# Expert 0's weights in twelve pieces behind the weight units of a hybrid encoder layer

## The chip, the core and the metric

The kernel runs on one core of one Trainium2 chip. The metric is the device time of one execution in microseconds. Of a profiled execution the page also gives the span, from its first to its last instruction. Five engines matter: TensorE (PE in the rows; PEld is its weight load), VectorE (DVE), ScalarE (ACT), GpSimd (POOL) and SyncE (SP), which here only issues transfers and waits. Transfers run on 16 DMA engines that all queues share.

## What is computed

One layer of a streaming encoder for 256 prompt rows, 64 sample rows and 16 meta rows of width 1024, in fp32. Cut to what matters here:

```python
q, k, v, xr, gr, gl = project_in(z, w_in, b_gate, pos)
attn = prompt_attention(q, k, v, sinks)          # sink_attention for the sample rows
rnn, conv_new, h_new = rglru_branch(xr, gr, ...)
g = sigmoid(gl)
mix = (g_attn * (attn @ w_pa) + g_rnn * (rnn @ w_pr)) @ w_o
z = layer_norm(ALPHA * z + mix)
for e in range(16):                               # top-1 group, top-2 experts in it
    h = silu(z @ w_gate[e]) * (z @ w_up[e])
    y = y + combine[:, e:e + 1] * (h @ w_down[e])
out = layer_norm(ALPHA * z + y)
```

Each expert has three matrices of 2 MB: w_gate and w_up (1024 x 512) and w_down (512 x 1024).

## The kernel before

The program has two parts that follow each other: the mixer (projections, attention, recurrence, merge, output projection) and the experts.

**The mixer's weights** come through a ring. All of w_in, w_branch_attn, w_branch_rnn and w_out is cut into 31 units of 256 columns, numbered in the order in which TensorE uses them: 0 to 2 query, key and value; 3 to 6 and 7 to 10 the recurrence's two inputs; 11 to 18 the merge gates (two gates, `ga` and `gl`, 8 banks each); 19 to 26 the branch projections, where odd units hold w_branch_attn (0.5 MB, two transfers of 256 KB) and even ones w_branch_rnn (1 MB); 27 to 30 w_out. `unit(u)` on SP (line 580) waits until TensorE has used unit u - 3, whose place it takes, and issues the transfer. Unit 30 has a place of its own, and waits for the last four projections.

Each half of a unit is split for precision: ScalarE makes a rounded copy (`high_of`, cast on line 551), VectorE the remainder (`low_of`, line 557), and TensorE makes one bank of it in `chan_split` with three matmuls per block of 128 rows (lines 852 to 854): 24 matmuls of 128x128 by 128x320 for a bank with eight blocks, 12 for w_branch_attn with four. ScalarE and VectorE work in program order, four halves ahead of TensorE (`AHEAD`). ScalarE also takes the gate banks out (line 1301) and, between the gates and the projections, makes the rounded copy of the recurrence's result, rnnT (line 1345); VectorE makes its remainder (line 1683), and TensorE waits for that before the first w_branch_rnn bank.

**The experts' weights** live in three slots, in memory that the mixer uses as scratch until unit 16 has been issued and the recurrence, the attention and the tail of the states are done; SP waits for these on lines 639 to 642. Then the loop on lines 644 to 647 issues the other units, and expert 0's three matrices, one transfer each, behind units 17, 19 and 23 (`PART_AFTER`). Expert 1's follow unit 30, and expert 2's the last use of w_out. From there SP loads expert i as soon as TensorE has turned the hidden rows of expert i - 3 (w_gate, w_up) and made its output (w_down).

In the expert stage TensorE runs `hidden` (w_gate, then w_up), the output of the expert before (`down`) and, where an expert has more than 64 rows, `rest`; all weights there are used by line 1063. A slot's arrival semaphores count its loads, 16 per transfer.

```python
            PART_AFTER = (U_GATE + 6, U_PROJ, U_PROJ + 4)
            ...
            for u in range(EARLY, NUNIT):
                unit(u)
                if u in PART_AFTER:
                    expert_part(0, PART_AFTER.index(u))
```

Of the kernel before, what the change touches and what calls it, by code (L numbers as in the profile page):

```python
# [60 lines left out]
U_QKV, U_XR, U_GR, U_GATE, U_PROJ, U_OUT = 0, 3, 7, 11, 19, 27  # L61
NUNIT = 31
# [123 lines left out]
def wait_past(eng, sem, n):  # L186

    if not (isinstance(n, int) and n == 0):
        eng.wait_ge(sem, n)
# [60 lines left out]
def build(nc, t, outs):  # L250
    (y_prompt, y_sample, meta_k, meta_v, win_k, win_v, conv_p, h_p, new_k, new_v, conv_s, h_s) = outs
    with ExitStack() as ctx:
# [3 lines left out]
        def sem(name):  # L256
            return ctx.enter_context(nc.semaphore(name))
# [224 lines left out]
        zeroed, zero_out = sem("zeroed"), sem("zero_out")  # L482
        ctrl_done = sem("ctrl_done")
        rows_scaled2 = sem("rows_scaled2")
        g_in = [sem(f"gate_in{i}") for i in range(3)]
        u_in = [sem(f"up_in{i}") for i in range(3)]
        d_in = [sem(f"down_in{i}") for i in range(3)]
# [14 lines left out]
        d_last = [sem(f"down_last{i}") for i in range(2)]  # L502
# [15 lines left out]
        def overflow_words(eng):  # L518

            return word(eng, W_COUNT, NOV), word(eng, W_BEFORE + LAST, NE)  # L520
# [50 lines left out]
        def _(sp):  # L571
# [8 lines left out]
            def unit(u):  # L580
                if u == NUNIT - 1:
                    for n in range(P_END - AHEAD, P_END):
                        M.arrived(sp, chan_of(n))
                elif u >= RING:
                    unit_consumed(sp, u - RING)
                dst, done = ring[at_ring(u)], unit_in[at_ring(u)]
                wide = dst.rearrange("p (k n) -> p k n", n=256)
                if u < U_PROJ:
                    col = 256 * u if u < U_GR else C_GR + 256 * (u - U_GR)
                    sp.dma_start(wide, w_in[:, :, col:col + 256]).then_inc(done, 16)  # L590
                elif u < U_OUT:
                    mp, kind = divmod(u - U_PROJ, 2)
                    cols = slice(256 * mp, 256 * mp + 256)
                    if kind == 0:

                        for g in range(NKV):
                            src = w_pa[256 * g:256 * g + 256, cols].rearrange("(c d) n -> d c n", d=HD)
                            sp.dma_start(wide[HD * g:HD * g + HD, 0:4], src).then_inc(done, 16)
                    else:
                        sp.dma_start(wide, w_pr[:, cols].rearrange("(k p) n -> p k n", p=P)).then_inc(done, 16)  # L600
                else:
                    c = 256 * (u - U_OUT)
                    sp.dma_start(wide, w_o[:, c:c + 256].rearrange("(k p) n -> p k n", p=P)).then_inc(done, 16)
# [12 lines left out]
                load_hidden(e, s)  # L616
                load_down(e, s)

            def expert_part(e, part):

                dst = (w_gate, w_up, w_down)[part][e]
                src = (t["w_gate"], t["w_up"], t["w_down"])[part][0, e]
                src = src.rearrange("(k p) f -> p k f", p=P) if part == 2 else src.rearrange("(p k) f -> p k f", p=P)
                sp.dma_start(dst, src).then_inc((g_in, u_in, d_in)[part][e], 16)

            PART_AFTER = (U_GATE + 6, U_PROJ, U_PROJ + 4)
            EARLY = U_GATE + 6
            unit(0)
            sp.dma_start(rows[0:DEC, 2, :], xs).then_inc(x_in[2], 16)
# [11 lines left out]
            sp.wait_ge(tail_staged, 1)  # L641
            sp.wait_ge(kv_out, 16 * 6)

            for u in range(EARLY, NUNIT):
                unit(u)
                if u in PART_AFTER:
                    expert_part(0, PART_AFTER.index(u))
            expert_part(1, 0)
            expert_part(1, 1)
            sp.wait_ge(merge_made, KD)  # L650
            expert_part(1, 2)
# [18 lines left out]
            count = sp.value_load(ctrl_i[0:1, W_COUNT:W_COUNT + 1], min_val=0, max_val=NOV)  # L670
            with sp.If(count > 0):
                with sp.Fori(0, count) as v:
                    sp.wait_ge(ya_full, v + LAST)
                    e = sp.value_load(ctrl_i[0:1, bass.ds(v, 1)], min_val=0, max_val=NE - 1)
# [116 lines left out]
        def _(pe):  # L791
# [9 lines left out]
            def parts(n):  # L801
                u, _, cols = piece_of(n)
                return high[n % AHEAD], low[u % RING][:, :, cols]
# [14 lines left out]
            for j, u in QKV_ORDER:  # L818
                n = TILE_ROWS[j]
# [46 lines left out]
            for j in range(3):  # L866
                n = OUT_ROWS[j]
# [5 lines left out]
            for j in range(3):  # L873
                n = TILE_ROWS[j]
# [113 lines left out]
            for kind, j in OUT_ORDER:  # L988
                n = OUT_ROWS[j]
# [9 lines left out]
                for h in range(2):  # L999
                    b = S.claim(pe, ("out", j, h))  # L1000
                    for q in range(2):
                        u = U_OUT + 2 * h + q
# [25 lines left out]
            for h in range(2):  # L1028
                for j in range(3):
                    n = OUT_ROWS[j]  # L1030
# [28 lines left out]
            def tiles(bank, cols, lhsT, rhs, kk, m):  # L1059

                for k in range(kk):
                    for j in range(P // m):
                        mm = nc.tensor.matmul(bank[m * j:m * j + m, cols], lhsT(k), rhs(k, j), start=(k == 0), stop=(k == kk - 1))  # L1063
                return mm

            def hidden(item, s, n, full):

                pe.wait_ge(xt_made, item + 1)
                pe.wait_ge(g_in[s], 16 * (n + 1))
                tiles(HB[s], slice(0, 256), lambda k: xT[s][:, k, 0:FIRST],  # L1070
                      lambda k, j: w_gate[s][:, k, 256 * j:256 * j + 256], KD, FIRST)
                if isinstance(item, int) and item == 0:
                    pe.wait_ge(route_done, 1)
                pe.wait_ge(u_in[s], 16 * (n + 1))
                tiles(HB[s], slice(256, 512), lambda k: xT[s][:, k, 0:FIRST],
                      lambda k, j: w_up[s][:, k, 256 * j:256 * j + 256], KD, FIRST).then_inc(full, 1)

            def down(i, s, n):
                pe.wait_ge(d_in[s], 16 * (n + 1))
                pe.wait_ge(hta_made, i + 1)  # L1080
                wait_past(pe, ya_made, i)
                tiles(YB, slice(0, 512), lambda k: hT_a[:, P * (k % 2) + FIRST * (k // 2):P * (k % 2) + FIRST * (k // 2) + FIRST],
                      lambda k, j: w_down[s][:, k, 512 * j:512 * j + 512], KF, FIRST).then_inc(ya_full, 1)
# [38 lines left out]
            def rest(s, n, b, last=False):  # L1122

                pe.wait_ge(yb_made, b + 1)
                tiles(BB, slice(0, P), lambda k: xT[s][:, k, FIRST:CAP], lambda k, j: w_gate[s][:, k, P * j:P * j + P], KD, REST)
                tiles(BB, slice(P, 2 * P), lambda k: xT[s][:, k, FIRST:CAP], lambda k, j: w_up[s][:, k, P * j:P * j + P], KD, REST)\
                    .then_inc(hb_full, 1)
                pe.wait_ge(hb_made, b + 1)
                nc.tensor.transpose(BB[:, 2 * P:3 * P], hid_b, ident).then_inc(htb_full, 1)
                for done, count in [(d, 16) for d in d_last] if last else [(d_in[s], 16 * (n + 1))]:  # L1130
                    pe.wait_ge(done, count)
                pe.wait_ge(htb_made, b + 1)
                tiles(BB, slice(0, 256), lambda k: hT_b[:, REST * k:REST * k + REST],
                      lambda k, j: w_down[s][:, k, 256 * j:256 * j + 256], KF, REST).then_inc(yb_full, 1)
# [6 lines left out]
            def round_of(n, first):  # L1141
                for s in range(3):
                    i = 3 * n + s
                    hidden(i, s, n, ha_full)
                    if not (first and s == 0):
                        down(i - 1, (s - 1) % 3, n if s else n - 1)
                    turn(i + 1, (s + 1) % 3, n + (s + 1) // 3)
                    if first and s == 0:
                        pe.wait_ge(ctrl_done, 1)
                    maybe_rest(i, s, n)  # L1150
                    turn_hidden(ha_made, i + 1, hta_full)
# [7 lines left out]
            count, total = overflow_words(pe)  # L1159
# [18 lines left out]
        def _(act):  # L1178
# [87 lines left out]
            def exps(c):  # L1266
                act.wait_ge(max_ready, c + 1)
                n = sum(k for _, k in chunk_blocks(c))
                off = chunk_keys(c)[2] if c < 4 else 0
                for g in range(4):  # L1270
                    b = S.arrived(act, ("S", c, g))
                    run(prob[c % 2][:, g, off:n], b[:, 0:n - off], ACT.Exp, bias=nm[:, c % 2, g:g + 1], scale=HD ** -0.5,
                        accum_out=rs[:, c % 2, g:g + 1]).then_inc(S.f_free(("S", c, g)), 1)
                run(es[:, c % 2, :], m_c[:, c % 2, :], ACT.Exp).then_inc(exp_made, 1)
# [35 lines left out]
            def turned_probs(c):  # L1310

                for i, (_, n) in enumerate(chunk_blocks(c)):
                    b = M.arrived(act, ("PT", c, i))
                    if i == 0 and c >= 1:
                        M.arrived(act, ("PV", c - 1))
                    nc.scalar.copy(pT[0:n, i, :], b[0:n, :]).then_inc(M.f_free(("PT", c, i)), 1)
# [626 lines left out]
```

## Time and profile before

| | us |
|---|---|
| median of 3 runs | 621.37 |
| lowest, highest | 620.83, 622.94 |
| the profiled execution's own time | 619.75 |
| its span | 617.9 |
| TensorE busy (matmuls) | 522.2 |
| VectorE busy | 253.0 |
| ScalarE busy | 150.8 |
| GpSimd busy | 65.0 |
| mean granted TensorE clock (1 is 2.4 GHz) | 0.942 |

All times inside the program are of the profiled execution, from the start of its span. The 1.85 us between its time and its span lie around the program. The mixer's projections (units 17 to 26) run from about 180 to 264 us, the output projection to 308, routing to 337, the experts to about 580, and the gathering and last norm to the end. DMA moves 157.11 MB in the span; 46464 of the 55102 packets are SP's queue.

### The profile page before, as it was taken

What the parts mean: (1) busy time and instruction counts of PE and PEld (TensorE: products, weight loads), DVE (VectorE), ACT (ScalarE), POOL (GpSimd) and SP (SyncE); (2) the same over time, 40 slices, a digit from 0 to 9 for tenths busy, and PEclk for the clock granted to TensorE, in tenths of its full rate; (3) what the DMA queues carried; (4) which work ended last, traced back from release to release, by engine and by line L of the source; (5) the groups of instructions that cost most, each with busy time, mean ns of one, the idle gap of its engine ahead of it and who ended that gap; (6) DMA issues with size and microseconds to landing.
All of it is one profiled execution on the core that took longest, in us unless ns stands there. A gap on an engine that the chain in (4) does not pass through costs nothing.

```text
span 617.9 us, 9325 instructions
## 1 busy us (share of the span) xinstructions
PE 522.2 (85%) x3626; PEld 392.2 (63%) x3627; DVE 253.0 (41%) x531; ACT 150.8 (24%) x285; POOL 65.0 (11%) x86
## 2 busy tenths in 40 slices
PE   4788998999989896999989897788798999797650
PEld 1787984988989895988676554444455555453310
DVE  2934986779464453413365121110112121111277
ACT  3434369875534422100020010000010010000010
POOL 4291400000000000010001600000001000000300
PEclk9999999999999997999978899988899999899885
DMA  8399640424257647486193599999999999999632
GB/s 231 106 221 332 173 136 1 137 69 137 69 170 280 231 143 198 137 333 282 47 387 138 171 344 408 401 405 397 405 399 396 383 394 420 412 423 422 260 86 85
DMA packets 55102, 157.11 MB, mean 254 GB/s; under 512 B 3542, under 2 KB 36018, under 8 KB 50964
## 3 DMA queue, kind: packets, MB, share of 16 engines
q1 hardware_dynamic: 46464, 135.11, 58.7%
q0 software_dynamic: 4784, 13.52, 8.0%
q10 hardware_dynamic: 3812, 7.88, 3.4%
q8 instruction: 31, 0.51, 0.3%
q14 instruction: 11, 0.09, 0.0%
HBM read 144.71 MB, written 11.78 MB: 253 GB/s over the span
## 4 chain that ended last, share of the span: by engine, by line
PE 67%; DMA 14%; DVE 8%; issue 4%; ACT 4%; SPq 1%; POOL 0%; DVEq 0%; POOLq 0%; ACTq 0%
PE bank L1063 25%; PE bank L852 8%; PE bank L854 8%; PE bank L853 7%; PE bank L1006 7%; DMA expert_slots<-in_w_up 5%; DMA expert_slots<-in_w_branch_rnn 4%; DMA expert_slots<-in_w_in 2%; PE bank L1056 2%; DMA expert_slots<-expert_rows,slot_i 1%; PE bank L814 1%; DMA expert_rows<-work 1%; PE bank L935 1%; DVE work L1471 1%; DVE small L1456 1%
## 5 line engine op out<-in xcount | busy, mean ns | idle before, releaser
L1063 PE MATMUL bank<-expert_slots,work 128*64 128x256 f32 (+3 forms) x1584 | 189.9, 414 | 13.8 <-DVE work L1811 5.7
L1063 PEld LDWEIGHTS bank<-expert_slots,work 128*64 128x64 f32 (+1 forms) x1584 | 106.0, 139 | 86.1 <-issue 46.8
L852 PE MATMUL bank<-z_high,weights_high 128*128 128x320 f32 (+1 forms) x320 | 101.8, 318 | 13.4 <-DVE weights_low L557 10.7
L854 PE MATMUL bank<-z_high,weights_low 128*128 128x320 f32 (+1 forms) x320 | 101.0, 316 | 0.0
L557 DVE TENSOR_TENSOR weights_low<-expert_slots,weights_high 128x1024 fp32r<-128x1024 f32 (+1 forms) x54 | 62.4, 1183 | 48.7 <-ACT weights_high L551 48.6
L853 PE MATMUL bank<-z_low,weights_high 128*128 128x320 f32 (+1 forms) x256 | 79.5, 310 | 0.0
L852 PEld LDWEIGHTS bank<-z_high,weights_high 128*128 128x128 f32 x320 | 61.9, 193 | 15.1 <-DVE weights_low L557 11.7
L551 ACT CAST weights_high<-expert_slots 128x1024 fp32r<-128x1024 f32 (+1 forms) x54 | 52.4, 988 | 54.2 <-DMA expert_slots<-in_w_in 17.7
L1838 DVE SCALAR_TENSOR_TENSOR work<-work,bank 128x256 f32<-128x256 f32 (+1 forms) x18 | 7.3, 406 | 133.6 <-ACT work L1376 127.7
L854 PEld LDWEIGHTS bank<-z_high,weights_low 128*128 128x128 f32 x320 | 61.7, 193 | 0.0
L853 PEld LDWEIGHTS bank<-z_low,weights_high 128*128 128x128 f32 x256 | 48.0, 188 | 0.0
L1376 ACT ACTIVATE work<-bank 128x256 f32<-128x256 f32 x16 | 6.2, 384 | 160.6 <-PE bank L1063 160.6
L1006 PE MATMUL bank<-expert_slots,work 128*128 128x256 f32 (+1 forms) x192 | 41.9, 380 | 1.1 <-DVE work L1695 1.1
L1006 PEld LDWEIGHTS bank<-expert_slots,work 128*128 128x128 f32 (+1 forms) x192 | 32.9, 172 | 9.7 <-DVE work L1695 1.4
L753 POOL DMA_INDIRECT work<-z_rows,index_i x15 | 13.7, 916 | 232.2 <-PE bank L1056 161.6
L1811 DVE COPY work<-bank 128x384 f32<-128x384 f32 x32 | 16.4, 552 | 50.3 <-PE bank L1056 50.3
L833 PE MATMUL bank<-weights_high,z_high 128*128 128x256 f32 (+1 forms) x72 | 21.2, 294 | 3.6 <-DVE weights_low L557 2.0
L1088 PE MATMUL bank<-const,work 128*128 128x128 f32 x32 | 6.7, 292 | 20.7 <-issue 20.7
L1056 PEld LDWEIGHTS bank<-const,work 96*128 96x128 f32 x128 | 15.6, 206 | 11.8 <-issue 11.7
L853 PE MATMUL bank<-rnn_low,weights_high 128*128 128x320 f32 x64 | 21.6, 337 | 0.0
L739 POOL DMA_DIRECT2D out<-small x1 | 0.5, 526 | 194.4 <-DVE small L1699 194.4
L1382 ACT COPY work<-bank 128x512 f32<-128x512 f32 x15 | 8.8, 586 | 49.7 <-PE bank L1063 49.7
(274 smaller groups left out, 625.2 us busy)
## 6 DMA issues: line engine op xcount, KB each, us to landing
expert_slots<-in_w_gate SPq DMA_DIRECT2D x16, 2048.0 KB, 13.2
expert_slots<-in_w_up SPq DMA_DIRECT2D x16, 2048.0 KB, 18.1
expert_slots<-in_w_down SPq DMA_DIRECT2D x15, 2048.0 KB, 16.0
expert_slots<-in_w_in SPq DMA_DIRECT2D x19, 1024.0 KB, 5.4
expert_slots<-in_w_branch_rnn SPq DMA_DIRECT2D x4, 1024.0 KB, 8.2
expert_slots<-in_w_out SPq DMA_DIRECT2D x4, 1024.0 KB, 5.2
expert_rows<-work ACTq DMA_DIRECT2D x30, 128.0 KB, 7.8
expert_rows<-work POOLq DMA_DIRECT2D x6, 384.0 KB, 9.5
```

The lines of the kernel that those rows point to most:

```text
L551: nc.scalar.copy(high[n % AHEAD][:, ks, :], raw[u % RING][:, ks, cols]).then_inc(high_made, 1)
L557: nc.vector.tensor_tensor(low[u % RING][:, ks, cols], raw[u % RING][:, ks, cols], high[n % AHEAD][:, ks, :], ALU.subtract)\
L753: nc.gpsimd.indirect_dma_start(out=xg[s][0:CAP, :], out_offset=None, in_=z1_dram[:, :], in_offset=bass.IndirectOffsetOnAxis(ap=index_i[0:C ...
L833: nc.tensor.matmul(b[0:n, 0:256], zh[:, k, z], wh[:, k, :], start=(k == 0), stop=False)
L852: nc.tensor.matmul(o, wh[:, k, :], xh, start=(k == 0), stop=False)
L853: nc.tensor.matmul(o, wh[:, k, :], xl, start=False, stop=False)
L854: mm = nc.tensor.matmul(o, wl[:, k, :], xh, start=False, stop=(k == kk - 1))
L1006: mm = nc.tensor.matmul(b[0:n, 256 * q:256 * q + 256], merged[:, k, P * j:P * j + n], w[:, k, :], start=(k == 0), stop=(k == KD - 1))
L1056: mm = nc.tensor.transpose(TB[h][:, k * CAP:k * CAP + CAP], cols[:, 4 * h + k, :], ident[0:CAP, 0:CAP])
L1063: mm = nc.tensor.matmul(bank[m * j:m * j + m, cols], lhsT(k), rhs(k, j), start=(k == 0), stop=(k == kk - 1))
L1382: nc.scalar.copy(yo[s], YB[:, :]).then_inc(ya_made, 1)
L1811: cp = V.tensor_copy(xT[s][:, 4 * h:4 * h + 4, :], TB[h][:, 0:4 * CAP].rearrange("p (k c) -> p k c", c=CAP))
```

## The change

Expert 0's three matrices are cut into four pieces each, 512 KB: w_gate and w_up by pairs of their eight row blocks, w_down by its four. Behind each of units 17 to 28 SP issues one piece: w_gate's behind 17 to 20, w_up's behind 21 to 24, w_down's behind 25 to 28. All twelve count on one new semaphore, `first_in`, and expert 0's first matmul waits for all of them (192). Since expert 0 no longer counts on the semaphores of slot 0, the other waits on these are lower by one load. Experts 1 to 15 are loaded as before.

```diff
+        first_in = sem("first_in")
...
-            def expert_part(e, part):
+            def expert_part(e, part, q=None):
...
-                sp.dma_start(dst, src).then_inc((g_in, u_in, d_in)[part][e], 16)
-
-            PART_AFTER = (U_GATE + 6, U_PROJ, U_PROJ + 4)
+                if q is None:
+                    sp.dma_start(dst, src).then_inc((g_in, u_in, d_in)[part][e], 16)
+                else:
+                    n = dst.shape[1] // 4
+                    ks = slice(n * q, n * q + n)
+                    sp.dma_start(dst[:, ks, :], src[:, ks, :]).then_inc(first_in, 16)
+
...
+            piece = 0
             for u in range(EARLY, NUNIT):
                 unit(u)
-                if u in PART_AFTER:
-                    expert_part(0, PART_AFTER.index(u))
+                for _ in range(1 if u < NUNIT - 1 else 12 - piece):
+                    if piece < 12:
+                        expert_part(0, piece // 4, piece % 4)
+                        piece += 1
...
                 pe.wait_ge(xt_made, item + 1)
-                pe.wait_ge(g_in[s], 16 * (n + 1))
+                if isinstance(item, int) and item == 0:
+                    pe.wait_ge(first_in, 16 * 12)
+                else:
+                    pe.wait_ge(g_in[s], 16 * (n + 1 if s else n))
...
                 if isinstance(item, int) and item == 0:
                     pe.wait_ge(route_done, 1)
-                pe.wait_ge(u_in[s], 16 * (n + 1))
+                else:
+                    pe.wait_ge(u_in[s], 16 * (n + 1 if s else n))
...
             def down(i, s, n):
-                pe.wait_ge(d_in[s], 16 * (n + 1))
+                wait_past(pe, d_in[s], 16 * n if s == 0 else 16 * (n + 1))
...
-                for done, count in [(d, 16) for d in d_last] if last else [(d_in[s], 16 * (n + 1))]:
-                    pe.wait_ge(done, count)
+                for done, count in [(d, 16) for d in d_last] if last else [(d_in[s], 16 * n if s == 0 else 16 * (n + 1))]:
+                    wait_past(pe, done, count)
```

What moves on SP, first around units 17 to 22 (line 590 issues units 17 and 18 of w_in, line 598 the pairs of w_branch_attn, line 600 w_branch_rnn, line 624 expert 0's parts; in the changed program these lines are 591, 599, 601 and 630). Before:

```order
L624 DMA expert_slots<-in_w_gate 128x4096
L590 DMA expert_slots<-in_w_in 128x8x256
L598 DMA expert_slots<-in_w_branch_attn 64x4x256 x2
L624 DMA expert_slots<-in_w_up 128x4096
L600 DMA expert_slots<-in_w_branch_rnn 128x8x256
```

and of the change:

```order
L630 DMA expert_slots<-in_w_gate 128x1024
L591 DMA expert_slots<-in_w_in 128x8x256
L630 DMA expert_slots<-in_w_gate 128x1024
L599 DMA expert_slots<-in_w_branch_attn 64x4x256 x2
L630 DMA expert_slots<-in_w_gate 128x1024
L601 DMA expert_slots<-in_w_branch_rnn 128x8x256
```

Unit 20, the last row of each, stood behind all of w_gate and w_up, and now stands behind three quarters of w_gate, of which one lies between it and unit 19.

The second place is around units 23 to 26. Before:

```order
L598 DMA expert_slots<-in_w_branch_attn 64x4x256 x2
L624 DMA expert_slots<-in_w_down 128x4x1024
L600 DMA expert_slots<-in_w_branch_rnn 128x8x256
L598 DMA expert_slots<-in_w_branch_attn 64x4x256 x2
L600 DMA expert_slots<-in_w_branch_rnn 128x8x256
```

and of the change:

```order
L599 DMA expert_slots<-in_w_branch_attn 64x4x256 x2
L630 DMA expert_slots<-in_w_up 128x1024
L601 DMA expert_slots<-in_w_branch_rnn 128x8x256
L630 DMA expert_slots<-in_w_up 128x1024
L599 DMA expert_slots<-in_w_branch_attn 64x4x256 x2
L630 DMA expert_slots<-in_w_down 128x1024
L601 DMA expert_slots<-in_w_branch_rnn 128x8x256
```

Between units 23 and 24 a piece of 512 KB has taken the place of the whole w_down, 2 MB, and a piece now stands behind each of the others too.

## Rows read from the trace of the kernel before

**Rows 1.** The page, part 4: chain that ended last, by engine, by line

```profile
PE 67%; DMA 14%; DVE 8%; issue 4%; ACT 4%; SPq 1%; POOL 0%; DVEq 0%; POOLq 0%; ACTq 0%
PE bank L1063 25%; PE bank L852 8%; PE bank L854 8%; PE bank L853 7%; PE bank L1006 7%; DMA expert_slots<-in_w_up 5%; DMA expert_slots<-in_w_branch_rnn 4%; DMA expert_slots<-in_w_in 2%; PE bank L1056 2%; DMA expert_slots<-expert_rows,slot_i 1%; PE bank L814 1%; DMA expert_rows<-work 1%; PE bank L935 1%; DVE work L1471 1%; DVE small L1456 1%
```

**Rows 2.** Chain in order of time, 165:345: start us, us, what

```profile
200.84 7.59 DMA expert_slots<-in_w_branch_rnn
...
209.83 1.27 ACT z_high L1345
211.12 2.90 DVE rnn_low L1683 x2
214.07 0.41 PE bank L852
...
226.44 14.32 DMA expert_slots<-in_w_branch_rnn
240.79 1.05 ACT weights_high L551
...
243.15 0.63 PE bank L852
...
337.11 7.15 PE bank L1063 x64
```

**Rows 3.** Windows: busy time by stretch, columns in the first line

```profile
core 0: us, PE busy (x) PEld busy (x) DVE busy (x) ACT busy (x) POOL busy (x), PEclk, DMA share, GB/s
170.83:172.49 1.66, 0.00 (x1) 0.00 (x1) 1.61 (x3) 0.48 (x1) 0.00 (x0) 1.00 0.79 228
200.84:207.85 7.01, 7.01 (x50) 7.01 (x49) 0.69 (x1) 1.56 (x3) 0.00 (x0) 1.00 0.76 283
...
211.37:214.07 2.70, 0.00 (x1) 0.01 (x1) 2.70 (x3) 2.70 (x4) 0.00 (x0) 1.00 0.63 187
214.07:222.92 8.85, 8.85 (x50) 8.85 (x51) 5.26 (x8) 1.20 (x2) 0.00 (x0) 0.81 0.19 64
...
226.44:233.48 7.04, 7.04 (x50) 7.04 (x49) 2.58 (x5) 1.14 (x2) 0.00 (x0) 1.00 0.93 338
...
237.00:243.15 6.15, 0.01 (x1) 0.01 (x1) 1.28 (x2) 1.99 (x2) 0.00 (x0) 0.66 1.00 191
243.15:253.20 10.05, 10.05 (x50) 10.05 (x51) 6.15 (x10) 2.20 (x3) 0.00 (x0) 0.70 0.06 20
```

**Rows 4.** Timeline of SP: start us, us of issue, line, transfer

```profile
180.28 0.58 SPq L624 DMA_DIRECT2D expert_slots<-in_w_gate  x1
...
195.20 0.60 SPq L624 DMA_DIRECT2D expert_slots<-in_w_up  x1
...
224.23 0.61 SPq L624 DMA_DIRECT2D expert_slots<-in_w_down  x1
```

**Rows 5.** DMAs issued at 179.9, 211.4, 224.2, and L598: us to landing

```profile
expert_slots<-in_w_in SPq DMA_DIRECT2D x1, 1024.0 KB, 5.3
...
expert_slots<-in_w_branch_rnn SPq DMA_DIRECT2D x1, 1024.0 KB, 4.9
...
expert_slots<-in_w_down SPq DMA_DIRECT2D x1, 2048.0 KB, 11.2
...
DMA to landing us min/median/max: 3.6/4.4/9.1
```

**Rows 6.** Timeline of ACT: start us, us, what, idle before, releaser

```profile
208.45 1.05 ACT L551 CAST weights_high<-expert_slots 128x1024 fp32r<-128x1024 f32 x1 [3.57 <-DMA expert_slots<-in_w_branch_rnn]
209.41 0.52 ACT L1301 ACTIVATE expert_slots<-bank,small 128x320 f32<-128x320 f32 x1
```

**Rows 7.** Windows as in group 3, projections and expert stage

```profile
180.00:264.30 84.30, 74.93 (x480) 74.10 (x478) 35.80 (x48) 25.29 (x33) 0.00 (x0) 0.92 0.63 200
...
331.20:348.68 17.48, 14.66 (x108) 9.60 (x108) 4.76 (x19) 1.31 (x4) 10.67 (x6) 0.99 0.16 47
...
369.80:437.40 67.60, 52.94 (x362) 29.62 (x360) 9.10 (x21) 3.88 (x8) 3.61 (x4) 0.92 1.01 402
```

## The prediction, made before the changed kernel ran

> **What bounds the kernel now.** I read the shares of the chain that ended last first [rows 1]: TensorE holds 67% of the span, DMA 14%. Two items of that DMA share matter here: w_branch_rnn, 4% of 617.9 us, which are units of the weight ring, and w_up, 5%, which belongs to the expert stage at the end. The chain in order of time [rows 2] puts the w_branch_rnn share at two places: 7.59 us from 200.84, and 14.32 us from 226.44. Each begins as SP issues a 1 MB ring unit (20, then 24) and ends as it lands. SP's timeline [rows 4] says what stood ahead of each in the same queue: expert 0's w_up, 2 MB, issued at 195.20, and its w_down, 2 MB, issued at 224.23. The same kind of unit, issued at 211.4 with no 2 MB transfer ahead, lands in 4.9 us [rows 5].
>
> The windows [rows 3] show what this costs TensorE. A whole unit (two output banks of 24 matmuls each) takes 7.01 us at full clock, as from 200.84 to 207.85; a w_branch_attn unit has half as many and takes half, 3.5 us. Between 211.37 and 214.07 TensorE stands idle; the unit after it then takes 8.85 us, at a mean granted clock of 0.81. From 237.00 to 243.15 it is idle again, the granted clock falls to its lower level, 1.2 GHz, within the gap (its mean there is 0.66), and the next unit takes 10.05 us at 0.70. These two gaps are 8.85 of the 9.37 us for which TensorE is not busy between 180.00 and 264.30 [rows 7].
>
> **What the change does to these, term by term.** SP now issues a 512 KB piece behind each of units 17 to 28, as the rows of its program above show. So ahead of unit 20 stands a quarter of w_gate, and ahead of unit 24 a quarter of w_up.
>
> Unit 20. Today it lands at 208.43, ScalarE's cast has waited 3.57 us for it and begins at 208.45 [rows 6]. ScalarE is in order, so the last gate bank, done on TensorE at 207.85, is taken only at 209.41, the casts of rnnT begin at 209.83, VectorE's subtractions follow at 211.12, and TensorE starts at 214.07 [rows 2, 6]. If unit 20 lands in about 5 us (205.8), the cast runs from 205.8 to 206.9, before 207.85. Then the bank is taken at 207.85, the rnnT casts begin 0.42 us later (209.83 less 209.41), at 208.27, and TensorE starts 4.24 us after that (214.07 less 209.83): 212.51. The gap shrinks from 2.70 to 1.14 us: **1.56 us** saved. It does not vanish, since the chain of casts and subtractions is late next.
>
> The clock after that gap. A gap of 1.66 us at 170.83 left the granted clock at 1.00; the one of 2.70 was followed by 0.81 over 8.85 us [rows 3]. The 1.14 us that remain are nearer to the first, so I take the unit at 7.01 us: 8.85 less 7.01, **1.84 us** saved. Bounds: 0 and 1.84.
>
> Unit 24. TensorE now gets unit 21 done at 212.51 + 7.01 + 3.51 = 223.03, and SP issues unit 24 then. TensorE wants it after units 22 and 23, at 223.03 + 10.52 = 233.55; cast and subtraction need 2.36 us before that (243.15 less 240.79 [rows 2]), so it may land 8.2 us after its issue. A 1 MB unit alone takes 4.9, with w_down ahead 14.3 [rows 2, 5], 9.4 more; a quarter of that is 2.4, so 7.3: in time by 0.9 us. That is the dear end, since the piece is issued about 2 us ahead of the unit, behind unit 23's two half-size transfers; at the cheap end it costs nothing. Unit 26 stands in the same position. So the gap of **6.15 us** goes, and with it the slow unit behind: 10.05 less 7.01, **3.04 us**.
>
> Sum: 1.56 + 1.84 + 6.15 + 3.04 = **12.6 us**.
>
> What I cost at nothing. The nine more issues on SP take 0.4 to 0.6 us each [rows 4], and SP then waits for TensorE to free a ring slot, so this hides unless a wait were already over. A piece behind its own unit does not hold that unit up: unit 17, issued at 179.9 with all of w_gate 0.4 us behind it, landed in 5.3 us [rows 4, 5]. TensorE's new wait for all twelve pieces stands at expert 0's first matmul, at 337.11 [rows 2], some 324.5 after the shift; the last piece goes out behind unit 28, near 244, and even at the whole w_down's 11.2 us [rows 5] is there 70 us early. The dropped waits for up, down and gate of expert 0 save a few register steps. Bytes are unchanged, and the queue was busy for 0.63 of the projections [rows 7], so the pieces have room.
>
> Does the end follow? Expert 1's loads go out behind unit 30, and expert 2's once the last output unit is used; both waits are on TensorE. Then DMA is nearly idle, 0.16 from 331.20 to 348.68, until expert 0's hidden part frees slots, and from 369.80 it is saturated, at 1.01 and 402 GB/s [rows 7]. That stream paces the end, but its start hangs on TensorE's progress, so I let all 12.6 us through.
>
> The profiled execution took 619.75 us, 1.62 below the median of the runs shown, 621.37; its sum is 607.2. Against the median: 621.4 less 12.6 = **608.8 us**.
>
> One rule speaks against the change. The Trainium skill, "DMA: Bandwidth & Descriptors", section Rules for kernel authors, asks for at least 1 MiB in a DMA for full bandwidth, and its section Anatomy of one DMA gives each one some 2.0 us that do not depend on its size. If these 2.0 us held the queue, the arithmetic of the slower rival below would give 0.6 us of lateness in all, 609.4 as an estimate from that page. The trace so far speaks for latency that overlaps: unit 22 landed in 4.9 us behind two 256 KB transfers, which go out once unit 18 is used, at 207.85 [rows 3, 5].
>
> **The rivals.**
>
> 1. The first stall stays, in part or whole. If unit 20 still lands at 208.4, only 6.15 + 3.04 = 9.2 us are saved: 612.2. If it lands in time but the clock falls after the 1.14 us that remain, 10.8 are: 610.6. For it: pieces also stand ahead of unit 20. Against: the nearest goes out about 5.6 us before it, where w_up goes today [rows 2, 4], and is a quarter of the w_up that cost it 2.7 us (7.6 less 4.9). Chance 0.12.
>
> 2. Slower: a piece holds the queue for a fixed time of its own, so that small transfers come one after the other. Place: the stretch of 10.5 us between two w_branch_rnn units, which holds 1 MB, 0.5 MB of w_branch_attn and two pieces, 2.6 MB, at the 338 GB/s of 226.44 to 233.48 [rows 3] 7.8 us. That leaves 2.7 us for two pieces; a unit has 3.3 us in hand (8.2 less 4.9). The shortest landing of a 256 KB transfer is 3.6 us [rows 5]. Were all of it held, two would take 7.2, 4.5 too much in each of three stretches, 13.5, less the 3.3 in hand: 10.2 us of gaps, and three gaps that lower the clock cost 5.5 to 9.1 us more (1.84 to 3.04 each). That is 15.7 to 19.3 lost against 12.6 won: 624.5 to 628.1. It decides from 2.5 to 3.1 us held per piece, by the price of the clock. Against it: that unit 22 came in 4.9 us behind two small transfers. Chance 0.04.
>
> 3. The same with less held, or a slow queue: units 24 and 26 come 1 to 3 us late each. For it: from 237.00 to 243.15 DMA was busy at 1.00 and moved only 191 GB/s [rows 3]. Loss 2 to 6 us, so 611 to 615. Chance 0.07.
>
> 4. The gain is given back: the expert weights' stream, which is in the chain with w_up's 5% [rows 1], ends when it did, whatever its start. That gives 619 to 621.4. Against: the idle DMA before 348.68 [rows 7]. Chance 0.05.
>
> That fewer or other pieces are issued than said is excluded by the order's rows.
>
> **How the numbers follow.** The forecast has the remaining 0.72, with 606.5 to 611 of its own: the runs before spread over 2.1 us, and all of the first gap gone would give 607.6. Range: 606.5 to 613.0, with the first rival whole and the cheap part of the third; outside lie the fourth, the second and the dear part of the third. 0.3% of 621.4, about what a measurement of this kernel can tell from no change, is 1.9 us. Faster: the forecast, the first and third rivals, 0.91. Same: the fourth, 0.05. Slower: the second, 0.04.
>
> **What would show it.** Unit 20 should land near 206, and no cast of it wait for DMA past 207; TensorE's idle time near 211 should be about 1.1 us with the clock at 1.00 after it; no gap and no lower clock should stand from 212.5 to 251; unit 24 should land within 8.2 us of its issue; expert 0's first matmul should start near 324.5 and not wait for the pieces; the expert stage should be as long as before. The forecast is wrong if units 24 and 26 are what TensorE still waits for, or if expert 0 starts 12 us earlier and the end does not.

## The result, and the profile after

The changed kernel takes 612.13 us (median of 4 runs, 609.67 to 615.16) against 621.1 us of the kernel before beside it (4 runs, 616.93 to 622.94): a ratio of 0.9885, with an interval of 0.9839 to 0.9931. Ratios and means, here and below, leave out slow executions (over 1.5% above the fastest of the same kernel beside them); medians do not. Over its executions in this study the changed kernel has a mean of 612.4 us (17, 608.87 to 616.91) and the kernel before 619.8 us (54, 614.01 to 624.76): 7.4 us less, where the standard errors of the two means, 0.5 and 0.4, leave plus or minus 1.3. The forecast was 12.6 less.

The profiled execution took 609.67 us with a span of 607.8. The page's part 4, to be held against [rows 1]:

```profile
PE 69%; DMA 12%; DVE 8%; issue 4%; ACT 4%; SPq 1%; DVEq 0%; POOL 0%; POOLq 0%; ACTq 0%
PE bank L1071 25%; PE bank L860 8%; PE bank L862 8%; PE bank L861 8%; PE bank L1014 7%; DMA expert_slots<-in_w_up 5%; DMA expert_slots<-in_w_in 2%; PE bank L1064 2%; DMA expert_slots<-expert_rows,slot_i 1%; DMA expert_slots<-in_w_branch_rnn 1%; PE bank L822 1%; DMA expert_rows<-work 1%; PE bank L943 1%; DVE work L1483 1%; DVE small L1468 1%
```

The w_branch_rnn share has fallen from 4% to 1%: one of its two places is gone. Which one, the chain in order of time says (start us, us, what; lines 860, 1014, 1071, 1357 and 1695 were 852, 1006, 1063, 1345 and 1683):

```profile
201.06 7.40 DMA expert_slots<-in_w_branch_rnn
...
209.85 1.25 ACT z_high L1357
211.13 2.90 DVE rnn_low L1695 x2
...
214.08 0.41 PE bank L860
...
254.30 27.89 PE bank L1014 x128
...
326.65 7.15 PE bank L1071 x64
```

Around the first gap the rows are nearly those of [rows 2]: unit 20 still lands 7.40 us after its issue (it was 7.59), and TensorE still starts at 214.08 (214.07). The wait on the unit issued near 225 is gone. ScalarE's row says the same of unit 20: its cast waited 3.38 us for it, where it had waited 3.57 [rows 6]:

```profile
208.48 1.05 ACT L552 CAST weights_high<-expert_slots 128x1024 fp32r<-128x1024 f32 x1 [3.38 <-DMA expert_slots<-in_w_branch_rnn]
```

The windows of the same stretches as in [rows 3] and [rows 7]:

```profile
core 0: us, PE busy (x) PEld busy (x) DVE busy (x) ACT busy (x) POOL busy (x), PEclk, DMA share, GB/s
201.06:208.07 7.01, 7.01 (x50) 7.01 (x49) 0.69 (x1) 1.56 (x3) 0.00 (x0) 1.00 0.64 222
211.59:214.08 2.49, 0.00 (x0) 0.00 (x1) 2.49 (x3) 2.49 (x4) 0.00 (x0) 1.00 0.79 202
214.08:221.41 7.33, 7.33 (x50) 7.33 (x51) 5.05 (x8) 1.21 (x2) 0.00 (x0) 1.00 0.62 220
...
235.49:242.53 7.04, 7.04 (x50) 7.04 (x49) 4.54 (x8) 1.14 (x2) 0.00 (x0) 1.00 0.83 292
180.00:253.80 73.80, 70.64 (x481) 70.07 (x480) 35.70 (x49) 25.57 (x33) 0.00 (x0) 1.00 0.70 228
320.80:337.95 17.15, 14.53 (x110) 9.48 (x109) 5.53 (x23) 1.24 (x4) 10.40 (x6) 1.00 0.16 47
359.40:427.00 67.60, 53.64 (x358) 29.56 (x354) 8.98 (x20) 3.87 (x8) 3.62 (x4) 0.87 1.01 397
```

The first gap is 2.49 us after 2.70. The unit behind it runs at full clock this time, 7.33 us after 8.85. The second gap is no longer there, and the unit that stood behind it takes 7.04 us after 10.05. In this pair of profiles that is 0.21 + 1.52 + 6.15 + 3.01 = 10.9 us. From unit 20's issue to the first matmul of the output projection (line 1014) the stretch went from 64.13 to 53.24, the same 10.9. Expert 0 starts at 326.65 after 337.11, and the span is 10.1 shorter, so in this pair nearly all of it reaches the end. The experts' stream looks as before: DMA is nearly idle ahead of it and then moves 397 GB/s (402 before).

The landings, in the order units 17, 20, 22, 24, the piece behind 24, and unit 26 (last column: us from issue to landing):

```profile
expert_slots<-in_w_in SPq DMA_DIRECT2D x1, 1024.0 KB, 5.6
expert_slots<-in_w_branch_rnn SPq DMA_DIRECT2D x1, 1024.0 KB, 7.4
expert_slots<-in_w_branch_rnn SPq DMA_DIRECT2D x1, 1024.0 KB, 7.7
expert_slots<-in_w_branch_rnn SPq DMA_DIRECT2D x1, 1024.0 KB, 7.7
expert_slots<-in_w_up SPq DMA_DIRECT2D x1, 512.0 KB, 8.5
expert_slots<-in_w_branch_rnn SPq DMA_DIRECT2D x1, 1024.0 KB, 7.6
```

Unit 24 comes 0.5 us before the latest time at which it does no harm (8.2 us after its issue). TensorE's waits, from 240 to 345, have none for the twelve pieces at expert 0's first matmul (line 1071):

```profile
PE bank L1014 <- DVE work L1707: 1.1, 1, 1.1
PE bank L1029 <- DVE work L1761: 0.4, 1, 0.4
PE bank L1071 <- DVE work L1823: 0.2, 1, 0.2
```

### The profile page after: what moved, and what is told of

It reads as the page before. It is cut to its first block, busy times and chain, and to the rows that moved or that the text cites. A ratio compares the mean times of both kernels' runs of the same rounds, so it can differ in the third digit from the quotient of the medians.

```text
span 607.8 us, 9332 instructions
## 1 busy us (share of the span) xinstructions
PE 520.6 (86%) x3626; PEld 389.3 (64%) x3627; DVE 252.4 (42%) x531; ACT 150.8 (25%) x285; POOL 65.0 (11%) x86
## 4 chain that ended last, share of the span: by engine, by line
PE 69%; DMA 12%; DVE 8%; issue 4%; ACT 4%; SPq 1%; DVEq 0%; POOL 0%; POOLq 0%; ACTq 0%
PE bank L1071 25%; PE bank L860 8%; PE bank L862 8%; PE bank L861 8%; PE bank L1014 7%; DMA expert_slots<-in_w_up 5%; DMA expert_slots<-in_w_in 2%; PE bank L1064 2%; DMA expert_slots<-expert_rows,slot_i 1%; DMA expert_slots<-in_w_branch_rnn 1%; PE bank L822 1%; DMA expert_rows<-work 1%; PE bank L943 1%; DVE work L1483 1%; DVE small L1468 1%
## 5 line engine op out<-in xcount | busy, mean ns | idle before, releaser
L860 PE MATMUL bank<-z_high,weights_high 128*128 128x320 f32 (+1 forms) x320 | 99.7, 312 | 7.2 <-DVE weights_low L558 4.6
L862 PE MATMUL bank<-z_high,weights_low 128*128 128x320 f32 (+1 forms) x320 | 99.3, 310 | 0.0
L860 PEld LDWEIGHTS bank<-z_high,weights_high 128*128 128x128 f32 x320 | 60.2, 188 | 8.6 <-DVE weights_low L558 5.3
L862 PEld LDWEIGHTS bank<-z_high,weights_low 128*128 128x128 f32 x320 | 60.1, 188 | 0.0
L842 PE MATMUL bank<-weights_low,z_high 128*128 128x256 f32 (+1 forms) x72 | 21.0, 292 | 0.0
L843 PE MATMUL bank<-weights_high,z_low 128*128 128x256 f32 (+1 forms) x72 | 20.9, 290 | 0.0
```

Source lines behind the costliest of these rows:

```text
L842: nc.tensor.matmul(b[0:n, 0:256], zh[:, k, z], wl[:, k, :], start=False, stop=False)
L843: mm = nc.tensor.matmul(b[0:n, 0:256], zl[k // 4][:, k % 4, z], wh[:, k, :], start=False, stop=(k == KD - 1))
L860: nc.tensor.matmul(o, wh[:, k, :], xh, start=(k == 0), stop=False)
L862: mm = nc.tensor.matmul(o, wl[:, k, :], xh, start=False, stop=(k == kk - 1))
```

## The experiments

The theory after this result: the gain is that w_down no longer stands ahead of unit 24; unit 20 is late for a reason that the change does not touch. Rivals: the piece behind unit 20 delays it in place of w_up; the size of the transfers matters, not their place; the sizes in the first profile of before are not typical. Below, "the stretch" is always the time from unit 20's issue to the output projection's first matmul, and a time is followed by its ratio to the kernel before, with the interval.

**The changed kernel again, and the piece behind unit 20 taken away.** The first kernel is the changed one unedited. The second moves unit 20's piece behind unit 22:

```diff
-                for _ in range(1 if u < NUNIT - 1 else 12 - piece):
+                for _ in range({20: 0, 22: 2}.get(u, 1)):
```

> The changed kernel again, unedited, to fix its time beside the others on one chip. The profiled pair differs by 10.1 us (617.9 less 607.8 of span). If the gain of the projections reaches the end in every execution, the ratio is near 0.984 (10 us of 621). If part of it is given back in executions without a profile, the ratio stays near the 0.9885 of the first comparison. In the profile unit 20 should again land 7 to 8 us after its issue and TensorE's gap near 211 be about 2.5 us.

> The piece behind unit 20 goes out behind unit 22 instead, everything else as in the change. Theory A, a transfer queued right behind a w_branch_rnn unit slows that unit: unit 20 lands in about 5 us (near 206), the gap near 211 falls from 2.5 to about 1.1 us, and the time is 1.4 us under the changed kernel's; unit 22 with two pieces behind it lands in 7.7 us or more, without a stall. Theory B, it is what stands ahead of unit 20: nothing ahead is changed, so it still lands in 7.4 us, the gap stays 2.5 and the time is the same. Theory C, unit 20 is slow at this place whatever the queue holds: as B.

The first gave 611.47 us, ratio 0.9854 (0.9808 to 0.9899); unit 20 landed in 6.3 us, the first gap was 1.38, the stretch 52.12. The second gave 612.9, 0.9852 (0.9801 to 0.9904). With nothing right behind it, unit 20 landed no earlier:

```profile
expert_slots<-in_w_branch_rnn SPq DMA_DIRECT2D x1, 1024.0 KB, 7.4
```

The gap was 2.49 us again, but this time the clock fell within it (mean 0.88) and stayed low into the unit behind, so its stretch was 54.49 (windows, columns as above):

```profile
212.99:215.48 2.49, 0.01 (x1) 0.01 (x1) 2.49 (x3) 2.49 (x4) 0.00 (x0) 0.88 1.00 319
215.48:224.06 8.58, 8.58 (x50) 8.58 (x51) 5.25 (x8) 1.19 (x2) 0.00 (x0) 0.84 0.61 213
```

So unit 20 is late without a piece behind it.

**Place or size.** Two edits of the kernel before, which keep the three 2 MB transfers whole. One puts them behind units 17, 18 and 27:

```diff
-            PART_AFTER = (U_GATE + 6, U_PROJ, U_PROJ + 4)
+            PART_AFTER = (U_GATE + 6, U_GATE + 7, U_OUT)
```

the other behind the last ring unit, ahead of expert 1's:

```diff
-                if u in PART_AFTER:
-                    expert_part(0, PART_AFTER.index(u))
+            for part in range(3):
+                expert_part(0, part)
             expert_part(1, 0)
```

> The kernel before, with expert 0's three transfers left whole and only moved: w_gate behind unit 17, w_up behind 18, w_down behind 27. If the place of the transfers is what matters and not their size, unit 20 lands in about 5 us, unit 24 too, both gaps are as small as the chain of casts lets them (1.1 us and none), and the time is 1 to 2 us under the changed kernel's. If the size matters, so that a unit anywhere near a 2 MB transfer is late, unit 19 or 20 is late behind w_up and TensorE's gap near 211 stays at 2.5 us or grows, and the time is that of the changed kernel or above.

> The kernel before, with all of expert 0's loads taken out of the projections and issued whole behind unit 30, ahead of expert 1's. Theory A and B: no unit meets expert traffic, all w_branch_rnn units land in about 5 us, the gap near 211 is about 1.1 us, and TensorE reaches the output projection some 12 us earlier than before (near 253); the 12.6 MB of two experts need some 31 us at 402 GB/s and fit under the 43 us of the output projection, so the time is about 1.5 us under the changed kernel's. Theory C: unit 20 still lands in 7.4 us and the gap stays 2.5 us. A rival to all: unit 30, or the norm's rows behind it on ScalarE's queue, or expert 2's loads come late behind 12.6 MB, and the output projection or expert 0 starts late; then the time is above the changed kernel's.

They gave 611.18 (0.9846, 0.9798 to 0.9894) and 610.52 us (0.9841, 0.9786 to 0.9896), against the same runs of the kernel before as the changed kernel's 611.47. The stretches are 52.02 and 52.20, with no second gap and no lower clock in them. So the place of the transfers is the cause, and cutting them is one way to change it. The kernel with all three behind unit 30 has no expert traffic among units 17 to 26 at all; its landings of unit 20 and then unit 24 are:

```profile
expert_slots<-in_w_branch_rnn SPq DMA_DIRECT2D x1, 1024.0 KB, 6.3
expert_slots<-in_w_branch_rnn SPq DMA_DIRECT2D x1, 1024.0 KB, 5.3
```

Unit 20 is late without any of the transfers that the change moves. Its traffic, by windows of 1 us (it is issued at 202.72), ends in a thin tail:

```profile
203.00:204.00 1.00, 1.00 (x9) 1.00 (x9) 0.21 (x1) 0.76 (x2) 0.00 (x0) 1.00 0.27 23
204.00:205.00 1.00, 1.00 (x9) 1.00 (x8) 0.48 (x1) 0.00 (x0) 0.00 (x0) 1.00 0.77 257
205.00:206.00 1.00, 1.00 (x9) 1.00 (x8) 0.00 (x0) 0.00 (x0) 0.00 (x0) 1.00 1.06 377
206.00:207.00 1.00, 1.00 (x9) 1.00 (x8) 0.00 (x0) 0.53 (x1) 0.00 (x0) 1.00 0.98 347
207.00:208.00 1.00, 1.00 (x9) 1.00 (x8) 0.00 (x0) 0.00 (x0) 0.00 (x0) 1.00 0.08 28
208.00:209.00 1.00, 1.00 (x9) 1.00 (x8) 0.00 (x0) 0.00 (x0) 0.00 (x0) 1.00 0.05 17
```

Its slow start is not what sets it apart: in the first two microseconds from the issue, unit 20 moves 16 and 177 GB/s and unit 22 of the same profile 31 and 196, and unit 22, without such a tail, landed in 4.9 us.

**w_down alone.** Of the changed kernel, w_gate and w_up go back to whole transfers behind units 17 and 19; w_down stays in four pieces, now behind units 23 to 26, so that one still stands ahead of unit 24. Expert 0's first matmul waits for these six transfers:

```diff
-            piece = 0
             for u in range(EARLY, NUNIT):
                 unit(u)
-                for _ in range(1 if u < NUNIT - 1 else 12 - piece):
-                    if piece < 12:
-                        expert_part(0, piece // 4, piece % 4)
-                        piece += 1
+                if u in (U_GATE + 6, U_PROJ):
+                    expert_part(0, int(u == U_PROJ))
+                if U_PROJ + 4 <= u < U_PROJ + 8:
+                    expert_part(0, 2, u - U_PROJ - 4)
...
-                    pe.wait_ge(first_in, 16 * 12)
+                    pe.wait_ge(first_in, 16 * 6)
```

> One part of the change alone: w_gate and w_up whole behind units 17 and 19 as before, only w_down in four pieces behind units 23 to 26. If all of the gain comes from the second gap and the clock behind it (9.2 us of the forecast), unit 24 lands in 7 to 8 us, that gap is gone, unit 20 still lands in 7.4 to 7.6 us with a gap near 211 of 2.5 to 2.7, and the time equals the changed kernel's within the interval. If the pieces of w_gate and w_up gain something of their own at the first gap, the time is 1.5 us or more above the changed kernel's.

It gave 613.43 us (10 runs), 0.9905 (0.9866 to 0.9943). The stretch is 52.73, within the changed kernel's own (53.24, 52.12, 51.91); the means, 612.2 and 612.4, differ by less than their errors (1.0 and 0.5). Its TensorE waits from 160 to 260 hold the first gap and not the second (line 859 is the projections' first matmul, 1694 VectorE's subtraction for rnnT):

```profile
PE bank L859 <- DVE rnn_low L1694: 2.0, 1, 2.0
PE bank L859 <- DVE weights_low L558: 1.7, 1, 1.7
PE bank L1013 <- DVE work L1706: 1.1, 1, 1.1
```

Unit 20 landed in 6.9 us here, with the whole w_up ahead. So taking the whole w_down away from unit 24 makes the gain alone, as far as these runs can tell.

**The kernel before again.** To see how typical the first profile was, the unedited kernel before was profiled three more times.

> The kernel before, unedited, for a second profile of it and more executions. In the first profile it needs 64.1 us from the issue of unit 20 to the first output matmul (200.84 to 264.97). If that is typical, the second profile shows 63 to 65 us there, both gaps and the lower clock behind each, and what the time misses of the 11 to 12 us gained there is lost later, in the expert stage or the end. If it is not typical, this stretch is shorter here (60 to 62 us), and the change had less to take away than the first profile said.

> The kernel before, for a third profile. Over all executions so far the change is worth 8.1 us (620.4 less 612.4), the stretch from unit 20's issue to the first output matmul 10.7 us (63.1 less 52.4, from two profiles and three). If before's stretch is often shorter than in the first two profiles, it is 59 to 61.5 us here, and the profiles overstated what there was to gain. If it is 62 to 64 again, some 2 us are lost or won by chance outside this stretch.

> As the third profile of the kernel before, once more: 59 to 61.5 us from unit 20's issue to the first output matmul if the first two profiles were dear ones, 62 to 64 if not.

The first of them, timed against the same program, gave 622.1 and 618.3 us, a ratio of 1.0039 (0.9997 to 1.008). Its first gap and the unit behind it:

```profile
212.91:215.35 2.44, 0.00 (x1) 0.00 (x1) 2.44 (x3) 2.44 (x4) 0.00 (x0) 1.00 0.53 145
215.35:224.22 8.87, 8.87 (x50) 8.87 (x51) 5.26 (x8) 1.21 (x2) 0.00 (x0) 0.81 0.24 81
```

The next two took 618.43 and 616.21 us, beside 617.51. The windows of all four parts (first gap, unit behind it, second gap, unit behind it) in the first of these two:

```profile
211.23:213.25 2.02, 0.01 (x1) 0.01 (x1) 2.02 (x3) 2.02 (x4) 0.00 (x0) 1.00 0.44 113
213.25:220.58 7.33, 7.33 (x50) 7.33 (x51) 5.26 (x8) 1.31 (x2) 0.00 (x0) 1.00 0.33 115
234.65:239.57 4.92, 0.00 (x0) 0.00 (x0) 1.28 (x2) 1.99 (x2) 0.00 (x0) 0.96 0.92 237
239.57:248.25 8.68, 8.68 (x50) 8.68 (x51) 6.16 (x10) 2.19 (x3) 0.00 (x0) 0.83 0.04 13
```

and in the second:

```profile
213.90:216.41 2.51, 0.01 (x1) 0.01 (x1) 2.51 (x3) 2.51 (x4) 0.00 (x0) 1.00 0.62 160
216.41:223.74 7.33, 7.33 (x50) 7.33 (x51) 5.27 (x8) 1.21 (x2) 0.00 (x0) 1.00 0.27 92
237.81:241.70 3.89, 0.00 (x0) 0.00 (x1) 1.28 (x2) 2.28 (x3) 0.00 (x0) 1.00 0.93 252
241.70:250.56 8.86, 8.86 (x50) 8.86 (x51) 6.15 (x10) 1.90 (x3) 0.00 (x0) 0.81 0.12 38
```

The gap of 6.15 us that the forecast rests on is 4.92 and 3.89 here, and after the first gap the clock did not fall at all. The changed kernel was profiled a third time, too:

> The changed kernel again, for a third profile and more executions on another chip. The stretch from unit 20's issue to the first output matmul should again be 52 to 53.5 us, 9 to 12 us under the 64.1 and 62.0 of the two profiles of before. If all of that reaches the end, the ratio over all executions comes to 0.982 to 0.985; if some 2 us are lost behind it, to 0.987.

612.45 us, 0.9885 (0.9827 to 0.9943). Unit 20 landed in 5.6 us; windows of the first gap, the unit behind it, and the unit that used to stand behind the second gap:

```profile
214.98:216.13 1.15, 0.00 (x1) 0.00 (x1) 1.15 (x2) 0.27 (x1) 0.00 (x0) 1.00 0.76 215
216.13:223.46 7.33, 7.33 (x50) 7.33 (x51) 4.06 (x7) 2.08 (x3) 0.00 (x0) 1.00 0.74 254
237.53:244.57 7.04, 7.04 (x50) 7.04 (x50) 3.93 (x7) 1.14 (x2) 0.00 (x0) 1.00 0.87 298
```

The same profile answers a row on which the forecast leaned. The gap of 1.66 us near the start of the projections, which left the clock at 1.00 in [rows 3], is followed by a lower clock here:

```profile
172.88:174.54 1.66, 0.00 (x1) 0.00 (x1) 1.61 (x3) 0.48 (x1) 0.00 (x0) 1.00 0.79 201
174.54:183.47 8.93, 8.93 (x50) 8.93 (x51) 7.85 (x11) 1.53 (x3) 0.00 (x0) 0.81 0.23 80
```

The kernel with the whole transfers moved shows the same there (8.92 us at 0.81); in the kernel before that unit took 7.38 us at 1.00. The change does not touch this place.

**Why unit 20 is late by itself.** A theory that was formed on the way: unit 20 is the first load from w_branch_rnn. To the kernel with expert 0's weights behind unit 30, a load of w_branch_rnn was added behind unit 17, well before unit 20. Its data is not used, and expert 0's loads wait for it:

```diff
+                if u == EARLY:
+                    touched = slots[:, 0:UNIT].rearrange("p (k n) -> p k n", n=256)
+                    sp.dma_start(touched, w_pr[:, 256:512].rearrange("(k p) n -> p k n", p=P)).then_inc(touch, 16)
+            sp.wait_ge(touch, 16)
```

> All of expert 0 behind unit 30, and one more load of 1 MB, of w_branch_rnn's columns 256 to 511 into idle memory, behind unit 17 (an extra transfer whose data nothing uses). Theory D: unit 20 is late (6.3 us without any expert traffic, where units 22 and 26 take 4.9) since it is the first transfer from w_branch_rnn; then the extra load is the late one and unit 20 lands in about 5 us, the gap near 211 shrinks from some 1.4 to about 1.1 us. Theory E: it is late at this place of the program whatever was read before; then it still lands in 6.2 to 7.4 us.

Unit 20 landed in 5.1 us, the gap was 1.2, the stretch 51.90; 610.81 us, 0.9883 (0.9832 to 0.9935). That looked like support. Four runs followed: the load added to the changed kernel; a load of 128 KB (128 rows) only, in the kernel with everything behind unit 30; the same program as above a second time; and that program with 1 MB of w_out in place of w_branch_rnn.

> The changed kernel with one more load of 1 MB from w_branch_rnn (columns 256 to 511, whose data nothing uses) behind unit 17, ahead of the first piece. If unit 20's lateness is the first use of w_branch_rnn and not the pieces around it, it now lands in about 5 us (at most 6.6, what units 22 to 26 take at the least with a piece right behind them), TensorE's gap near 211 is 1.1 to 1.5 us, and the stretch from unit 20's issue to the first output matmul is 51.5 to 52.2 us, against 53.2 and 52.1 in the two profiles of the change. If the piece behind unit 20 is what holds it up, it still lands in 6.3 to 7.4 us.

> As the kernel with all of expert 0 behind unit 30 and an extra load from w_branch_rnn behind unit 17, but the extra load is 128 KB, of the first 128 of 1024 rows. If any first transfer from this tensor pays the price, unit 20 lands in about 5 us as with the whole 1 MB. If the price goes with the addresses touched, seven eighths of it are left and unit 20 lands in 6 us or more.

> All of expert 0 behind unit 30 and the extra 1 MB from w_branch_rnn behind unit 17, a second time. If the first use of w_branch_rnn is what makes unit 20 late, it lands in 4.9 to 5.3 us again. If the 5.1 us was chance, it can land anywhere from 5.5 to 7.4.

> The same with the extra 1 MB taken from w_out instead of w_branch_rnn. If it is the first use of w_branch_rnn itself that costs, unit 20 is late again, 5.5 to 7.4 us. If any extra transfer at that place makes it land early, it lands in 4.9 to 5.3.

They gave 611.32 us (0.987, 0.981 to 0.993), 613.87 (0.9882, 0.9813 to 0.995), and for the third and fourth one run each, 610.89 and 611.18 beside 617.51. Unit 20's row in the two executions of the third program, first run and repetition:

```profile
expert_slots<-in_w_branch_rnn SPq DMA_DIRECT2D x1, 1024.0 KB, 5.1
```

```profile
expert_slots<-in_w_branch_rnn SPq DMA_DIRECT2D x1, 1024.0 KB, 7.4
```

With the same program at 5.1 and at 7.4, the extra load does nothing that can be told from the scatter (6.5 in the changed kernel, 7.4 with the small load, 7.2 with w_out). The theory of the first load falls, and the 5.1 was not its doing.

The traces hold another candidate. In all sixteen profiles a packet of 16 KB from an instruction queue (q8 in the page's part 3) starts while unit 20 is under way, 0.2 us after its issue in the eleven without w_up ahead; none starts in the flight of unit 22. The q8 row of the first 2 us from unit 20's issue, in the execution that landed in 5.1 and in the one that landed in 7.4 (packets, MB, share of the 16 engines):

```profile
q8 instruction: 1, 0.02, 3.1%
```

```profile
q8 instruction: 1, 0.02, 4.4%
```

Of 16 engines over 2 us, these shares are 1.0 and 1.4 us of one engine. In the six profiles with no transfer right behind unit 20, packets of 1.0 to 1.1 us go with landings of 5.1, 6.2 and 6.3, and packets of 1.2 to 1.4 us with 7.2, 7.4 and 7.4. The thin tail moves at most 28 GB/s, about one sixteenth of the 402 that all engines reach [rows 7], so it looks like one engine that is behind the others. But the late ones lost 1.3 to 2.5 us against unit 22's 4.9, more than the packet took, and no run moved it: it is a candidate, not a shown cause.

## Why the prediction was right and wrong

The direction was right, and so were the mechanism and place of the larger part, the second gap; the mechanism of the first gap was wrong, and the size with it. The four terms, as the forecast had them and as the windows give them, in means over four profiles of the kernel before and three of the changed one:

| part | before, us | mean | changed, us | mean | saved | forecast |
|---|---|---|---|---|---|---|
| first gap | 2.70, 2.44, 2.02, 2.51 | 2.42 | 2.49, 1.38, 1.15 | 1.67 | 0.75 | 1.56 |
| unit behind it | 8.85, 8.87, 7.33, 7.33 | 8.10 | 7.33, 7.33, 7.33 | 7.33 | 0.77 | 1.84 |
| second gap | 6.15, 5.45, 4.92, 3.89 | 5.10 | none | 0 | 5.10 | 6.15 |
| unit behind it | 10.05, 8.91, 8.68, 8.86 | 9.13 | 7.04, 7.04, 7.04 | 7.04 | 2.09 | 3.04 |
| sum | 27.75, 25.67, 22.95, 22.59 | 24.74 | 16.86, 15.75, 15.52 | 16.04 | 8.7 | 12.6 |

8.7 us saved in the stretch agree with the 7.4, plus or minus 1.3, of the times. The 3.9 us by which the sum was too large have two sources. **3.0** of them are the kernel before: the one profiled execution had the longest parts of the four, 27.75 against a mean of 24.74. **0.9** are the changed kernel: the forecast had 1.14 + 7.01 + 0 + 7.01 = 15.16, measured were 16.04.

Step by step:

- **Unit 24 and the second gap.** Right in kind: with w_down away from it, unit 24 lands in time, the gap goes, and the clock does not fall. The size was that of one execution, in which the unit took 14.3 us; in the other three it took 13.6, 13.1 and 12.1.
- **The price of the lower clock.** The unit behind the second gap cost 3.04 us more than full clock in the first profile and 1.6 to 1.9 in the others. The forecast had no row for a second execution, and took the dear value for the price. The two terms of the second gap together saved 7.2 in place of 9.2.
- **Unit 20: the step that failed.** The forecast put its 7.6 us down to w_up ahead ("the w_up that cost it 2.7 us") and priced it without w_up at unit 22's 4.9. Without w_up right ahead it landed in 5.1 to 7.4 us (ten profiles, mean 6.5, among them those with no expert traffic); with the whole w_up issued 5.6 us ahead in 6.9 to 7.6 (five profiles, mean 7.2). So the price of w_up there is about 0.7 us, less than the scatter, and not 2.7; most of the lateness has another cause, which stays open. The first gap shrank by 0.75 us in place of 1.56, and in the first profile hardly at all. That is the first rival, "the first stall stays, in part or whole". That its 612.2 lies beside the measured 612.13 is luck: it let the second gap's terms save 9.2 and the first gap's nothing, where they saved 7.2 and 1.5.
- **The clock after the first gap.** The forecast let it follow the length of the gap. Gaps of 2.44 to 2.70 us came with a lower clock in three profiles and with full clock in others, and the gap of 1.66 us that it leaned on was followed by 0.81 in two; so part of this term was never the change's to win. Nor does the unit behind a gap take 7.01 us at full clock: it took 7.33 in every such profile, 0.32 more.
- **"A piece behind its own unit does not hold that unit up."** It holds for units 17 and 18 of w_in (5.1 to 5.6 us with a piece behind). With the pieces around them, units 22, 24 and 26 landed in 5.8 to 7.7 us, and in 4.9 to 5.3 with no expert traffic near, so the pieces next to a unit cost it up to 2.8 us. It cost the kernel nothing only because these units have 8.2 us; 0.5 of them were left. Whether the piece ahead or the one behind costs this is open.
- **The slower rival and the rule.** No piece held the queue for a time of its own that TensorE felt. The rule of the Trainium skill, "DMA: Bandwidth & Descriptors", Rules for kernel authors, that a DMA should have 1 MiB or more, would let whole transfers win; three of 2 MB in places that harm nothing took 611.18 us and twelve of 512 KB 611.47 on the same chip, which is no difference. Here the transfers hide behind other work, and their place decided, not their size. The 2.0 us in the forecast's estimate of 609.4 stand in the Trainium skill, "DMA: Bandwidth & Descriptors", Anatomy of one DMA, for transfers issued from GpSimd; these are issued on SP, and no run here shows a time that one of them holds the queue.
- **The end.** Expert 0's first matmul did not wait for the pieces, and in the first pair the experts' stream moved with TensorE, as forecast. Over the seven profiles the spans differ by 5.9 us in the mean, and not by 8.7: the changed kernel's were 1.5 longer ahead of the stretch and 1.3 behind it. From the stretch to the end took 351.9 to 356.5 us before and 353.5 to 358.0 after, so a loss of about 1 us there can neither be told nor excluded.

## What to carry to other kernels

A large transfer just ahead of a small one that is needed soon makes the small one late (here 2 MB issued 2.2 us ahead: 12.1 to 14.3 us in place of 4.9 to 5.3; 5.6 us ahead it cost some 0.7); move it or cut it so that each needed unit keeps some slack, and then look how little slack is left. Before pricing a stall from one execution, take a second profile of the same program: here the terms of the sum differed by 5 us between executions of one program, more than half of the gain. When a unit is late, look for the same unit in a variant with the suspected neighbour gone before charging the neighbour.

## What the hardware showed beyond this

Three things were not expected. The same program spread from 614.01 to 624.76 us over 54 executions, and a comparison of it with itself gave 1.0039 (0.9997 to 1.008), so a difference of 0.4% in one comparison says little here (the intervals were 0.4 to 0.7% to either side, wider than the 0.3% that the forecast took). After a gap of TensorE of nearly one length the granted clock went either way: 2.44 us were followed by 0.81 over the next unit, 2.49 once by 0.84 and once by 1.00, 2.51 by 1.00, and 1.66 by 0.81 in two profiles and 1.00 in the others. And the same 1 MB load, issued with no other transfer behind it and TensorE at the same work, landed in 5.1 us in one execution and in 7.4 in another; what decides between them stays open: the one theory that was tried fell, and the instruction packet beside the load was not tried.
